# K and V products moved ahead of the Fourier projection, with the second transform step between them

## The chip, the cores and the metric

One Trainium2 chip; the same program runs on its 8 cores. Each core reads the whole input and computes an eighth of the grid's columns, with a halo. The metric is the device time of the slowest core in microseconds (us).

## The reference, cut to what is computed here

Both layers of the backbone are computed; the change touches the even layer alone: a modulated RMS norm, one input projection, an mLSTM branch of 4 heads (query, key, value, gates) and a Fourier branch of 4 channel groups.

```python
mod_x = jax.nn.silu(c) @ ada_w[l] + ada_b[l]
shift_x, scale_x, gate_x = jnp.split(mod_x[:, None, :], 3, axis=-1)
hx = _rmsnorm(x, norm_g[l]) * (1 + scale_x) + shift_x
...
p = h @ win
qk = jax.nn.silu(_short_conv(p[..., :2 * D_A], conv_qk))
k = _to_heads(qk[..., D_A:])
v = _to_heads(p[..., 2 * D_A:3 * D_A])
u_b = p[..., 5 * D_A:5 * D_A + D_B]
...
y = jnp.fft.fft2(ug, axes=(1, 3), norm='ortho').real
return jnp.einsum('btgc,gcd->btgd', y, fw.astype(f32)).reshape(B, T, D_B)
```

## The kernel before, in words

All matmuls of the even layer are products of float32 split into a high and a low part: `three` (lines 848 to 853) issues three matmuls for one product. A weight tile is 128x1024 float32 (512 KB). SyncE (SP) loads it into one of 4 ring slots (`load`, line 562; a slot is free when the product that used it is done), ScalarE (ACT) makes the high part `w_hi` (`highs_to`), GpSimd (POOL) the low part `w_lo` (`low_part`), and then TensorE (PE) may use it. The order of the tiles is that of `weight_tiles` (line 73). Every engine runs its own list of instructions in order; the lists are written by hand. PSUM has 8 banks, used as 4 pairs in turn by the list `jobs_a` (class `Ring`): a product can start when the pair that it takes has been read by the reader of four jobs before.

The stages of one execution, with their names:

- **Start** (0 to 82 us). The tokens `x_raw` are normalised and transposed into `hx`; the first step of the Fourier transform along the sequence (`st`) is computed and spilled to DRAM (`spill`, `st_scratch`, 16 stores of 46 rows each). PE multiplies the conditioning vector with the scale third of `ada_w` (8 tiles, `ada_buf`, L875).
- **Second step and modulation** (103 to 148 us). The spilled first step comes back in six planes (`load_spilled`, `v_raw`), each is split (`v_hi`, `v_lo`) and multiplied (the job `st2`), scaled by VectorE (DVE) into `xh_t` and split into `xh_hi`, `xh_lo`. Between them stand the shift third of `ada_w` (8 tiles, `ada_split`, L885 and L886), the turned rows of the scale (L893, 2 columns) and of the shift (L893, 4 columns), and the modulations by DVE.
- **Fourier projection** (148 to 235 us). Nine weight tiles (`w128`, `wa` and `wb` for 4 groups) against `xh`, the products of the channel transform with the group's weights (`cf`, L939) and the mix (`yb`). DVE folds two weight tiles into sum and difference (`fold`). Under it, in 8 parts (`h_part`), DVE and ACT make the modulated `h_hi`, `h_lo` of all 1280 tokens. `gx` and `gc` are the gates' products for tokens and context. The result `yb_out` goes to DRAM.
- **K and V** (234 to 474 us). For each of the 4 heads two key tiles (`kx`, `kc`) and two value tiles (`v`). DVE computes the gates' chain (gate values, sums of `ada_more` over 8 tiles `ada` into `acc`, convolution, scans, `natural`), all of it one after the other in its list. PE needs the sum `acc` at the job `mod2` (L929) behind the first head's keys, and the chain's end at `cols`. Four windows of tokens are modulated and spilled as `hw_scratch`. The tiles `k_t` and `v_tok` of the 4 heads stay in SBUF until the attention.
- **z_b, heads, output projection `wo`, odd layer** (475 to 968 us). `wo` uses 16 weight tiles; among their loads stand the last six `ada` tiles and the first of 28 double tiles (`w_two`, 1 MB each) for the odd layer (`load_late`).

The lines that set the order around the change:

```python
jobs_a = [("st2", g) for g in G_ORDER[0:3]] + [("shift",), ("st2", G_ORDER[3]), ("mods",)]
jobs_a += [("st2", g) for g in G_ORDER[4:]]
jobs_f += [("gx",), ("gc",), ("yb", GROUPS - 1)]
jobs_a += jobs_f
```

Of the kernel before, what the change touches and what calls it, by code (L numbers as in the profile page):

```python
# [17 lines left out]
F32 = mybir.dt.float32  # L18
# [4 lines left out]
P = 128  # L23
# [41 lines left out]

WO_STEPS = [(m, 0) for m in range(4)] + [(m, 1) for m in range(4)] + [(m, half) for m in range(4, KB) for half in range(2)]
# [6 lines left out]
def weight_tiles():  # L73

    t = [("w128",)]
    for g in range(GROUPS):
        t += [("wa", g), ("wb", g)]
    t += [("gates",)]
    for h in range(HEADS):
        t += [("k", 2 * h), ("k", 2 * h + 1), ("v", h, 0), ("v", h, 1)]  # L80
# [69 lines left out]
def program(nc, vec_in, x_tok, ctx_tok, win_tok, ada_w, tiles, fourier_w, xw_in, fg_in, ada_b1, tab_ident, tab1_in,  # L150
# [14 lines left out]
    with ExitStack() as stack:  # L165
# [84 lines left out]
        r = Region(HR, HR + size([P, KB, TA]))  # L250
        mod_row = r("mod_row", [4, D])
        v_hi = [r(f"v_hi{i}", [P, D], F32R) for i in range(2)]
        v_lo = [r(f"v_lo{i}", [P, D], F32R) for i in range(2)]
# [3 lines left out]
        IN_HR = NB_ADA - 2 * RING + 1  # L257
        ada_at = [r.at + i * size([P, D]) for i in range(IN_HR)] + [HR - (i + 2) * size([P, D]) for i in range(2 * RING - 1)]
        r.at += IN_HR * size([P, D])
# [4 lines left out]
        HIGH_FROM = 6  # L264
# [6 lines left out]
        r = Region(KV, KV + size([P, KB, 2, NW]) * 2)  # L271
        xh_hi = r("xh_hi", [P, KB, 2, NW], F32R)
        xh_lo = r("xh_lo", [P, KB, 2, NW], F32R)
        r = Region(second, KV_END)
        v_raw = [r(f"v_raw{i}", [P, D]) for i in range(3)]
        xh_t = [r(f"xh_t{i}", [P, 256, C4]) for i in range(2)]
        after_t = r.at
        fw = [r(f"fw{i}", [P, 2, DH]) for i in range(2)]
        ccs = [r(f"ccs{i}", [P, 2, 2, P]) for i in range(2)]
        yb_out = r("yb_out", [P, 2, NW])  # L280
        r = Region(second, after_t)
# [98 lines left out]
        yb_dram = nc.dram_tensor("yb_scratch", [GROUPS, P, 2, NW], F32)  # L380
# [7 lines left out]
        jobs_a = [("st2", g) for g in G_ORDER[0:3]] + [("shift",), ("st2", G_ORDER[3]), ("mods",)]  # L388
        jobs_a += [("st2", g) for g in G_ORDER[4:]]
# [3 lines left out]
        jobs_f += [("gx",), ("gc",), ("yb", GROUPS - 1)]  # L393
        jobs_a += jobs_f
        for h in range(HEADS):
            for m in (2 * h, 2 * h + 1):
                jobs_a += [("kx", m), ("kc", m)]
                if h == 0 and m == 1:
                    jobs_a += [("mod2", 0)]
                if h == 2:  # L400
                    jobs_a += [("trw", m - 2)]
            if h == 1:
                jobs_a += [("cols", 0), ("cols", 1), ("cols", 2)]
            jobs_a += [("v", h, n) for n in range(3)]
            if h == 1:
                jobs_a += [("trw", 0), ("trw", 1)]
        jobs_a += [("rows",)]
# [94 lines left out]
        vst_landed = [sem(f"vst_landed{i}") for i in range(3)]  # L502
        v_high, v_low, v_low_first = sem("v_high"), sem("v_low"), sem("v_low_first")
# [5 lines left out]
        yb_spilled = sem("yb_spilled")  # L509
# [7 lines left out]
        c_yb, em_set, c_sel = sem("c_yb"), sem("em_set"), sem("c_sel")  # L517
# [32 lines left out]

        H_AFTER = (2, 1, 1, 1, 1, 1, 1, 0)
# [10 lines left out]
        def _(sp):  # L562
# [52 lines left out]
            def load_spilled(at_g):  # L615
                if at_g == 3:
                    sp.wait_ge(v_low_first, 1)
                elif at_g > 3:
                    sp.wait_ge(v_low, at_g - 3)
# [1762 lines left out]
```

## Time and profile before

| | us |
|---|---|
| median of 3 runs | 984.36 |
| lowest and highest run | 966.83, 989.67 |
| the profiled execution's own time | 969.55 |
| its span on the slowest core (core 0) | 968.0 |
| spans of the 8 cores | 958.1 to 968.0 |

The span runs from the first to the last instruction of a core. PE is busy for 88% of it, DVE for 47%, ACT for 34%, POOL for 31%. Read it by stage: what an engine's idle time costs depends on whether PE waits behind it.

### The profile page before, as it was taken

The numbers are of one execution on the slowest core, as the hardware profiler recorded it, in microseconds if no ns is written. First come the engines' busy times: TensorE is split into PE (matmuls) and PEld (weight loads), VectorE is DVE, ScalarE is ACT, GpSimd is POOL, SyncE is SP. The second block draws the span as 40 slices with busy tenths as digits, with TensorE's granted clock in tenths as the row PEclk, the third lists the DMA queues.
The fourth block names the chain that finished last, engine by engine and source line by source line (L and its number), as shares of the span: only waits on it lengthen the run. The fifth ranks groups of instructions, "written<-read, shape, count | busy, mean of one in ns | idle before, by whom it ended". The sixth has DMA issues, their size and how long they took to land.

```text
span 968.0 us, 13519 instructions; the slowest of 8 cores (958.1 to 968.0 us)
## 1 busy us (share of the span) xinstructions
PE 853.2 (88%) x4970; PEld 730.4 (75%) x4970; DVE 459.2 (47%) x550; ACT 325.1 (34%) x485; POOL 295.4 (31%) x181
## 2 busy tenths in 40 slices
PE   3572787779899999999999999999998997789996
PEld 2220666778799998989999688796785897769973
DVE  5431485673493605514124246567459345487102
ACT  7510433451312252322335527254275221220001
POOL 2400144241000316222164724826429332400000
PEclk9786669999989999999999999999999988989998
DMA  7442922323501313231635114235133449758850
GB/s 246 128 132 78 308 90 87 104 73 105 174 1 46 109 46 90 63 93 41 245 115 189 43 41 138 84 89 173 44 99 132 156 130 266 281 189 299 290 175 22
DMA packets 44681, 126.21 MB, mean 130 GB/s; under 512 B 11768, under 2 KB 15608, under 8 KB 44360
## 3 DMA queue, kind: packets, MB, share of 16 engines
q1 hardware_dynamic: 35720, 120.56, 38.6%
q10 hardware_dynamic: 8896, 4.78, 1.7%
q8 instruction: 41, 0.67, 0.3%
q14 instruction: 24, 0.20, 0.1%
HBM read 115.50 MB, written 9.83 MB: 129 GB/s over the span
## 4 chain that ended last, share of the span: by engine, by line
PE 63%; DMA 9%; DVE 7%; SPq 5%; POOL 4%; DVEq 3%; issue 3%; ACT 3%; POOLq 2%; ACTq 1%
PE ps L851 15%; PE ps L852 14%; PE ps L853 14%; PE ps L1232 6%; DMA ada<-in_ada_w 4%; PE ps L1141 3%; POOL w_lo L485 3%; PE ps L1262 3%; SPq L604 3%; DMA st_scratch<-st 2%; DMA w_raw<-in_tiles 2%; PE ps L1148 2%; SPq L612 2%; DVE acc L1681 2%; POOLq L839 2%
## 5 line engine op out<-in xcount | busy, mean ns | idle before, releaser
L485 POOL TENSOR_TENSOR w_lo<-w_raw,w_hi 128x1024 fp32r<-128x1024 f32 x70 | 180.6, 2583 | 299.2 <-ACT w_hi L1287 296.1
L1287 ACT ACTIVATE w_hi<-w_raw 128x1024 fp32r<-128x1024 f32 x70 | 72.9, 1053 | 64.7 <-DMA w_raw<-in_tiles 50.9
L851 PE MATMUL ps<-w_hi,h_hi 128*128 128x256 f32 x320 | 91.7, 286 | 0.0
L852 PE MATMUL ps<-w_lo,h_hi 128*128 128x256 f32 x320 | 91.3, 285 | 0.0
L853 PE MATMUL ps<-w_hi,h_lo 128*128 128x256 f32 x320 | 91.3, 285 | 0.0
L851 PE MATMUL ps<-hw,w_hi 128*128 128x368 f32 (+1 forms) x256 | 87.7, 343 | 1.4 <-POOL w_lo L485 1.4
L852 PE MATMUL ps<-hw,w_hi 128*128 128x368 f32 (+1 forms) x256 | 86.4, 337 | 0.0
L853 PE MATMUL ps<-hw,w_lo 128*128 128x368 f32 (+1 forms) x256 | 86.3, 337 | 0.0
L851 PE MATMUL ps<-h_hi,w_hi 128*128 128x512 f32 (+1 forms) x216 | 77.3, 358 | 2.7 <-DVE h_lo L1819 2.7
L1141 PE MATMUL ps<-p_buf,v_tok 128*128 128x368 f32 (+7 forms) x320 | 74.4, 377 | 5.9 <-DVEq L2109 5.6
L852 PE MATMUL ps<-h_lo,w_hi 128*128 128x512 f32 (+1 forms) x216 | 77.2, 357 | 0.0
L853 PE MATMUL ps<-h_hi,w_lo 128*128 128x512 f32 (+1 forms) x216 | 77.0, 356 | 0.0
L1141 PEld LDWEIGHTS ps<-p_buf,v_tok 128*128 128x128 f32 x320 | 53.5, 190 | 30.2 <-issue 12.1
L1681 DVE SCALAR_TENSOR_TENSOR acc<-ada,c_silu,acc 128x1024 f32<-128x1024 f32 x28 | 49.7, 1773 | 29.1 <-DMA ada<-in_ada_w 26.4
L851 PEld LDWEIGHTS ps<-w_hi,h_hi 128*128 128x128 f32 x320 | 62.3, 195 | 0.1
L852 PEld LDWEIGHTS ps<-w_lo,h_hi 128*128 128x128 f32 x320 | 62.2, 195 | 0.0
L853 PEld LDWEIGHTS ps<-w_hi,h_lo 128*128 128x128 f32 x320 | 62.2, 195 | 0.0
L838 POOL TENSOR_TENSOR p_sum<-p_sum,p_buf 128x368 f32<-128x368 f32 (+7 forms) x72 | 55.3, 788 | 7.2 <-DVEq L2109 3.7
L1148 PE MATMUL ps<-q_t,k_t 128*128 128x368 f32 x160 | 56.2, 478 | 0.0
L851 PEld LDWEIGHTS ps<-hw,w_hi 128*128 128x128 f32 x256 | 48.3, 189 | 5.3 <-issue 5.2
L2107 DVE SCALAR_TENSOR_TENSOR p_buf<-ps,p_buf 128x368 f32<-128x368 f32 (+7 forms) x80 | 28.7, 400 | 49.5 <-PE ps L1148 39.6
L851 PE MATMUL ps<-y_hi,w_hi 128*128 128x368 f32 x112 | 40.0, 357 | 12.1 <-POOL w_lo L485 12.1
(302 smaller groups left out, 1757.9 us busy)
## 6 DMA issues: line engine op xcount, KB each, us to landing
w_raw<-in_tiles SPq DMA_DIRECT2D x74, 512.0 KB, 3.7
w_two<-in_tiles SPq DMA_DIRECT2D x28, 1024.0 KB, 5.8
ada<-in_ada_w SPq DMA_DIRECT2D x32, 512.0 KB, 5.1
ada_buf<-in_ada_w SPq DMA_DIRECT2D x16, 512.0 KB, 16.7
x_raw<-in_x_tok SPq DMA_DIRECT2D x8, 512.0 KB, 12.3
hw<-hw_scratch SPq DMA_DIRECT2D x2, 1600.0 KB, 7.7
st_scratch<-st SPq DMA_DIRECT2D x16, 184.0 KB
v_raw<-st_scratch SPq DMA_DIRECT2D x5, 512.0 KB, 7.5
```

The source lines that it names most:

```text
L485: return eng.tensor_tensor(w_lo[s][:], w_raw[s][:], w_hi[s][:].bitcast(F32), ALU.subtract).then_inc(w_low, 1)
L604: sp.dma_start(ada_buf[n % NB_ADA][:], ada_w[0, k * P:(k + 1) * P, part * D:(part + 1) * D]).then_inc(ada_landed[n % NB_ADA], 16)
L838: pool.tensor_tensor(p_sum[:, d, a:b], p_sum[:, d, a:b], part, ALU.add)
L851: pe.matmul(dst, ah, bh, start=start, stop=False)
L852: pe.matmul(dst, ah, bl, start=False, stop=False)
L853: return pe.matmul(dst, al, bh, start=False, stop=stop)
L1141: ins = pe.matmul(ps[2 + d][:, m, a:b], v_tok[h][:, j, m * P:(m + 1) * P], p_buf[n % PB][:, at_:at_ + b - a], start=(j == 0), stop=(j == N ...
L1148: ins = pe.matmul(dst[:, 0:NW], k_t[h][:, i, j * P:(j + 1) * P], q_t[:, i, :], start=(i == 0), stop=(i == 1))
L1232: ins = pe.matmul(dst[:, m * P:(m + 1) * P], two[:, m % 2, k * P:(k + 1) * P], src[:, k, :], start=(k == 0), stop=(k == KB - 1))
L1262: ins = pe.matmul(ps[3][:, half, :], y2[g % 2][:, m, :], src[:, m % 2, half * 512:half * 512 + 512], start=(g == 0 and m == 0), stop=(last ...
L1287: act.activation(dst[:], src[:], ACT.Copy).then_inc(w_high, 1)
L1681: ins = dve.scalar_tensor_tensor(acc[:], buf[:], col, acc[:], ALU.mult, ALU.add)
```

## The change

The order of the even layer is turned round. The spilled first step isn't read back at once: all 8 shift tiles of `ada_w` follow the scale tiles, `h` is made right behind in 8 parts with two buffers `h_t`, and PE computes the gates and the first key tile of head 2 together, part by part, as the parts of `h` come. The heads' keys and values follow in the order 2, 3, 0, 1. The six `st2` jobs stand behind V of head 0 and between the products of head 1, each plane scaled into `xh_raw`, which is split into `xh_hi`, `xh_lo` in 8 parts at the end. Then comes the Fourier projection, in the order `wa`, `cf`, `wb`, `w128`, then groups 1 to 3; its result stays in SBUF (`y`). As `xh_raw` and the buffers need space, only two heads' `k_t` and `v_tok` have a place: heads 2 and 3 are stored to `kt_scratch` and `vt_scratch` (2 tiles of 1280 KB for each head) and loaded back behind the last `z_b` weight. The five `load_late` calls among the `wo` loads are gone; those tiles are issued behind the last `wo` load. The arithmetic is the same.

```diff
@@ weight_tiles
-    t = [("w128",)]
-    for g in range(GROUPS):
+    t = [("gates",)]
+    for h in KV_ORDER:
+        t += [("k", 2 * h), ("k", 2 * h + 1), ("v", h, 0), ("v", h, 1)]
+    t += [("wa", 0), ("wb", 0), ("w128",)]
+    for g in range(1, GROUPS):
         t += [("wa", g), ("wb", g)]
...
@@ program, jobs
-    jobs_f = [("cf", 0), ("w128",), ("wa", 0), ("wb", 0)]
+    jobs_f = [("wa", 0), ("cf", 0), ("wb", 0), ("w128",)]
...
+        ST2_AT = {("kc", 2 * KV_ORDER[3]): 1, ("kc", 2 * KV_ORDER[3] + 1): 2}
+        ST2_AT.update({("v", KV_ORDER[2], 2): 0})
+        ST2_AT.update({("v", KV_ORDER[3], n): 3 + n for n in range(3)})
+        jobs_a = [("shift",), ("mods",), ("gx",), ("gc",)]
+        for pos, h in enumerate(KV_ORDER):
...
@@ sync
+            for n in range(more, 2 * KB):
+                load_ada(n)
...
+            spill_head(1)
+            load(("k", 2 * d))
+            for i in range(2):
+                sp.wait_ge(hw_spilled[i], 16 * NWT)
...
+            for at_g in range(2):
+                load_spilled(at_g)
...
+            RA.wait(sp, ("st2", G_ORDER[-1]))
+            load(("w128",))
...
+            for m in range(RING, KB):
                 load(("zb", m))
...
+            for i in range(2):
+                sp.dma_start(k_t[2 + i][:], kt_dram[i]).then_inc(kv_back, 16)
+                sp.dma_start(v_tok[2 + i][:], vt_dram[i]).then_inc(kv_back, 16)
             for i in range(RING):
                 load(TILES[TI[("q", 0)] + i])
...
-                if b >= first + 5 and late < RING_LATE - RING:
-                    load_late(late)
-                    late += 1
@@ tensor
+            for k in range(KB):
+                pe.wait_ge(h_low, k + 1)
+                c = slice(k * P, (k + 1) * P)
+                for at_w, x, ctx in ((sg, start[0], start[1]), (sk, start[2], start[3])):
...
@@ scalar
+                    if pos == 2 and n == 1:
+                        for at_g in range(2):
+                            v_split(at_g)
...
+            for k in range(KB):
+
+                act.wait_ge(xh_scaled, FG)
+                act.activation(xh_hi[:, k], xh_raw[:, k], ACT.Copy).then_inc(xh_high, 1)
@@ vector
+                elif job[0] == "w128":
...
+                    column_128(0).then_inc(RA.out(job), 1)
+                    fold(1)
```

What stands on an engine is shown at three places. **TensorE behind the turned shift rows**, before: the last two `st2` planes and `cf` of group 0, then the Fourier tiles (`tab` is the transform's table, `fw` and `ccs` the group's weights and the channel transform; in brackets the semaphores waited for).

```order
L893 MATMUL ps<-ident,mod_row 128x4 [waits pair_free1,pair_free3]
L893 MATMUL ps<-ident,mod_row 128x4 x7
L851 MATMUL ps<-tab_1_57,v_hi_118 128x128 [waits pair_free2,v_low]
L851 MATMUL ps<-tab_1_57,v_hi_119 128x128 [waits pair_free3,v_low]
L939 MATMUL ps<-fw_155,ccs_157 128x256 [waits pair_free0,c_fw0]
L851 MATMUL ps<-xh_hi,w_hi_65 128x368 [waits pair_free1,xh_low,w_low]
L851 MATMUL ps<-xh_hi,w_lo_72 128x368 [waits pair_free2,xh_low,w_low]
```

The same place now: the gates (`w_hi_65`) and the first keys (`w_hi_70`) part by part, then the second key tile, which takes the pair of `gx`, and the `mod2` columns.

```order
L913 MATMUL ps<-ident,mod_row 128x4 [waits pair_free0]
L913 MATMUL ps<-ident,mod_row 128x4 x7
L871 MATMUL ps<-h_hi,w_hi_65 128x512 [waits pair_free0,pair_free1,w_low,h_low]
L871 MATMUL ps<-h_hi,w_hi_70 128x512
L871 MATMUL ps<-h_hi,w_hi_65 128x512 [waits h_low]
L871 MATMUL ps<-h_hi,w_hi_75 128x512 [waits pair_free2,w_low]
L871 MATMUL ps<-h_hi,w_hi_75 128x256 [waits pair_free3,w_low]
L949 MATMUL ps<-ones,acc_185 128x2 [waits pair_free0,acc_done]
L871 MATMUL ps<-w_hi_80,h_hi 128x256 [waits w_low,pair_free1]
```

What moved: the Fourier work is gone from between the shift and the gates, and one key tile instead of two stands between the gates and `mod2`. **TensorE at the Fourier projection**, now: the first tile `wa` waits for `xh_low` part by part; then `cf`, `wb` (`w_hi_75`), `w128` (`w_hi_80`) and `wa` of group 1 (`w_lo_67`).

```order
L871 MATMUL ps<-xh_hi,w_lo_72 128x368 [waits pair_free2,w_low,xh_low]
L871 MATMUL ps<-xh_hi,w_lo_72 128x368 [waits xh_low]
L959 MATMUL ps<-fw_154,ccs_156 128x256 [waits pair_free3,c_fw0]
L871 MATMUL ps<-xh_hi,w_hi_75 128x368 [waits pair_free0,w_low]
L871 MATMUL ps<-xh_hi,w_hi_80 128x368 [waits pair_free1,w_low]
L871 MATMUL ps<-xh_hi,w_lo_67 128x368 [waits pair_free2,w_low]
```

What moved: `w128` stood first and now stands directly ahead of `wa` of group 1; `wb` of group 0 stood there before. **SyncE at the last `z_b` weights**, before, from the loads of the Fourier result (`y_f`) to the last `z_b` weight; the first query weight comes next:

```order
L713 DMA y_f<-yb_scratch 128x736 x4
L568 DMA w_raw_76<-in_tiles 128x1024 [waits proj_done]
L568 DMA w_raw_81<-in_tiles 128x1024 [waits proj_done]
L568 DMA w_raw_66<-in_tiles 128x1024 [waits proj_done]
L568 DMA w_raw_71<-in_tiles 128x1024 [waits proj_done]
```

The same place now, from the last `z_b` weight to the first two query weights:

```order
L578 DMA w_raw_71<-in_tiles 128x1024 [waits proj_done]
L728 DMA k_t_91<-kt_scratch 128x2560
L729 DMA v_tok_92<-vt_scratch 128x2560
L728 DMA k_t_93<-kt_scratch 128x2560
L729 DMA v_tok_94<-vt_scratch 128x2560
L578 DMA w_raw_76<-in_tiles 128x1024 [waits proj_done]
L578 DMA w_raw_81<-in_tiles 128x1024 [waits proj_done]
```

What moved: four loads of 1280 KB stand ahead of the first query weight, and the four loads of `yb_scratch` are gone.

## Rows read from the trace of the kernel before

**Rows 1.** The page: PE's busy time; its granted clock in 40 slices.

```profile
PE 853.2 (88%) x4970; PEld 730.4 (75%) x4970; DVE 459.2 (47%) x550; ACT 325.1 (34%) x485; POOL 295.4 (31%) x181
PEclk9786669999989999999999999999999988989998
```

**Rows 2.** PE's waits, 0 to 145 us: total, times, longest.

```profile
PE ps L851 <- DVE v_lo L1750: 20.4, 1, 20.4
PE ps L893 <- ACT mod_row L1394: 4.3, 1, 4.3
```

**Rows 3.** PE's waits, 145 to 475 us.

```profile
PE ps L851 <- POOL w_hi L483: 10.6, 4, 3.4
PE ps L929 <- DVEq L1861: 3.8, 1, 3.8
PE ps L851 <- DVE u_lo L1844: 2.8, 1, 2.8
PE ps L851 <- DVE h_lo L1819: 2.7, 1, 2.7
```

**Rows 4.** PE's waits, 475 to 968 us.

```profile
PE ps L851 <- POOL w_lo L485: 13.5, 6, 6.2
```

**Rows 5.** Chain that ended last, 60 to 104 us: start, us, what.

```profile
72.17 22.32 DMA st_scratch<-st
94.61 5.45 DMA v_raw<-st_scratch
```

**Rows 6.** ACT's timeline, 60 to 190 us: start, us, instruction [idle before <- releaser].

```profile
86.18 1.06 ACT L1364 ACTIVATE ada_hi<-ada_buf 128x1024 fp32r<-128x1024 f32 x1 [19.46 <-DMA ada_buf<-in_ada_w]
87.46 1.06 ACT L1364 ACTIVATE ada_hi<-ada_buf 128x1024 fp32r<-128x1024 f32 x1 [0.22 <-DMA ada_buf<-in_ada_w]
```

**Rows 7.** Windows: stretch and length, busy us of PE, PEld, DVE, ACT, POOL, clock, DMA share, GB/s.

```profile
102.68:115.80 13.12, 13.12 (x61) 11.78 (x62) 6.28 (x8) 6.18 (x7) 4.73 (x2) 0.50 1.01 304
116.72:119.34 2.62, 2.62 (x25) 2.62 (x24) 2.42 (x3) 2.48 (x3) 0.00 (x0) 1.00 0.97 357
193.45:197.60 4.15, 4.15 (x26) 4.05 (x24) 3.92 (x6) 0.86 (x1) 0.00 (x0) 1.00 0.00 0
265.72:268.90 3.18, 3.18 (x16) 3.18 (x17) 2.94 (x5) 0.00 (x0) 0.00 (x0) 0.54 0.01 5
299.65:474.98 175.33, 175.33 (x1244) 163.51 (x1242) 59.33 (x51) 52.81 (x63) 44.94 (x20) 1.00 0.28 84
359.12:372.99 13.87, 13.87 (x76) 11.97 (x74) 3.75 (x3) 2.60 (x3) 9.23 (x5) 1.00 0.42 133
388.12:416.99 28.87, 28.87 (x244) 28.87 (x243) 12.94 (x11) 9.21 (x10) 6.13 (x3) 1.00 0.30 76
```

**Rows 8.** DVE's timeline, 60 to 300 us.

```profile
144.04 1.23 DVE L1786 TENSOR_TENSOR xh_t<-ps,gain 128x1024 f32<-128x1024 f32 x1 [2.22 <-PE ps L853]
234.75 1.12 DVE L1875 MEMSET g_s<- 64x1280 f32 x1 [16.02 <-PE ps L853]
264.25 1.28 DVE L1681 SCALAR_TENSOR_TENSOR acc<-ada,c_silu,acc 128x1024 f32<-128x1024 f32 x1 [2.73 <-DMA ada<-in_ada_w]
298.91 0.17 DVE L1727 TENSOR_TENSOR mod<-ps,vec 128x8 f32<-128x8 f32 x1 [0.19 <-issue]
```

**Rows 9.** Timeline, 156 to 167.2 us: the wait for `wa` of group 1.

```profile
159.14 0.48 ACT L1421 ACTIVATE u_hi<-ps 128x368 fp32r<-128x368 f32 x1 [5.26 <-PE ps L853]
166.42 0.41 PE L851 MATMUL ps<-xh_hi,w_lo 128*128 128x368 f32 x1 [3.38 <-POOL w_hi L483]
```

**Rows 10.** ACT's timeline, 225 to 475 us: the last window's store.

```profile
410.70 0.52 ACTq L1466 DMA_DIRECT2D hw_scratch<-wt_lo  x1
```

**Rows 11.** The view of DMA issues: count, KB each, median us to landing.

```profile
hw_scratch<-wt_lo ACTq DMA_DIRECT2D x4, 400.0 KB, 5.3
```

**Rows 12.** Chain that ended last, whole span, in the `wo` stage.

```profile
803.00 15.92 DMA ada<-in_ada_w
```

**Rows 13.** ACT's timeline, 795 to 840 us.

```profile
811.05 1.06 ACT L1287 ACTIVATE w_hi<-w_raw 128x1024 fp32r<-128x1024 f32 x1 [10.67 <-DMA w_raw<-in_tiles]
```

More of the change, by code:

```diff
@@ L964, in _ @@
                 ins.then_inc(RA.done, 1)
-                if at_g == 1:
-                    pe.wait_ge(mod_read, 1)
-                    pair_s = RA.slot(("shift",))
-                    for n in range(KB, KB + 2):
-                        ada_split(n, pair_s)
-                if at_g == 3:
-                    pair = RA.take(pe, ("mods",))
-                    RA.read(pe, ("shift",))
-                    turn_rows(pair[:, 0, :], 4).then_inc(RA.done, 1)
             def of_x(half):
@@ L1050, in _, with plane @@
                     ins.then_inc(RA.done, 1)
-                if h == 1:
+                    second_step(("v", h, n))
+                if pos == 1:
                     for n in range(2):
                         turn_window(n)
+            for job in jobs_f:
+                if job[0] == "cf":
+                    mix(job[1])
+                    continue
+                pair = RA.take(pe, job)
+                if job[0] in ("w128", "wa", "wb"):
+                    ri = 1 if job[0] == "wb" else 0
+                    def plane(k):
+                        if job == ("wa", 0):
+                            pe.wait_ge(xh_low, k + 1)
+                        return xh_hi[:, k, ri, :]
+                    ins = project(pair[:, 0, 0:NW], job, (plane, lambda k: xh_lo[:, k, ri, :]))
+                else:
+                    g = job[1]
+                    RA.read(pe, ("cf", g))
+                    RA.read(pe, ("wa", g))
+                    RA.read(pe, ("wb", g))
+                    if g == 0:
+                        RA.read(pe, ("w128",))
+                    for m in range(2):
+                        c = slice(m * P, (m + 1) * P)
+                        for i in range(2):
+                            ins = three(pair[:, m, 0:NW], cf_hi[:, i, c], cf_lo[:, i, c], u_hi[:, g % 2, i, :],
+                                        u_lo[:, g % 2, i, :], i == 0, i == 1)
+                ins.then_inc(RA.done, 1)
             pair = RA.take(pe, ("rows",))
@@ L1445, in _ @@
-            assert done_h == KB
+            for n in range(KB + 4, 2 * KB):
+                ada_high_of(n)
+            pair = RA.wait(act, ("shift",))
+            act.wait_ge(row_done, 1)
+            act.activation(mod_row[:], flat(pair[0:4]), ACT.Copy).then_inc(RA.out(("shift",)), 1)
+            highs_to(TI[("k", 2 * KV_ORDER[0])])
+            for k in range(KB):
+                act.wait_ge(ht_done, k + 1)
+                act.activation(h_hi[:, k, :], h_t[k % 2][:], ACT.Copy).then_inc(h_high, 1)
@@ new lines, in _, with scale_plane @@
+            h_raw(0)
+            for k in range(KB):
+                if k + 1 < KB:
+                    h_raw(k + 1)
+                dve.wait_ge(h_high, k + 1)
+                dve.tensor_tensor(h_lo[:, k, :], h_t[k % 2][:], h_hi[:, k, :].bitcast(F32), ALU.subtract).then_inc(h_low, 1)
+                dve.drain()
+            for i in range(2):
+                dve.tensor_scalar(sd[:, i, :], mod[:, SHIFT0, :], vec[:, D_VAL + i:D_VAL + i + 1], None, ALU.mult)
+            def scale_plane(at_g):
@@ L1872, in _ @@
             px, pc = RA.wait(dve, ("gx",)), RA.wait(dve, ("gc",))
-            RA.wait(dve, ("yb", GROUPS - 1))
+            for i in range(3):
+                dve.wait_ge(st1_spilled[i], 32 * len(range(i, NCX, 3)))
             dve.memset(g_s[:], 1.0)
```

636 lines of the change are left out of this document (296 added, 340 removed).

## The prediction

> **What bounds the kernel now.** I read the page first: TensorE is busy for 853.2 of 968.0 us and its granted clock is below full in the first quarter and hardly anywhere else [rows 1]. So the span is TensorE's work, plus its idle time, plus what the low clock adds, and each must be placed. The waits of the engine say where it idles: 20.4 us for the first plane of the second step and 4.3 us for the shift row [rows 2]; between 145 and 475 us 10.6 us for the folded weights, and 3.8, 2.8 and 2.7 us for the sum `acc`, `u_lo` and the first `h` [rows 3]; later 13.5 us for low parts of weights, 6.2 us of it in one wait [rows 4]. The windows give unit prices: a key tile (`kx` and `kc`) takes 13.87 us, a head's values 28.87, a Fourier weight 4.15, a plane of `st2` 2.62 at full clock, and the clock was at half, 1.2 GHz, for the 13.1 us behind the 20.4 us of idleness [rows 7]. From the second head's keys to `z_b`, 175.33 us, the engine never stops [rows 7]. In that tight stretch nothing can be won; the change can only win ahead of it.
>
> **Ahead of the gates.** The first-step stores hold up everything behind them: the last was issued at 72.17 and landed 22.32 us later, at 94.49; only then was `v_raw` loaded [rows 5]. The scale row's chain doesn't need it. Two `ada_buf` tiles that stand in the same queue among the stores were ready for ACT 1.28 us apart [rows 6]. So I let the six remaining shift tiles, now issued at 72.5 and not at 96, pass right behind the last store, at 95.8 to 102.2. ACT splits the first four ahead of the scale row: 98.1, the row 99.1, PE's turn 100.3, DVE's modulation 100.6. Eight splits at half clock, 1.7 us each, end at 114.2; the row, the turn, the modulation, two parts of `h_t`, `h_hi` and `h_lo` with 0.2 us at each handover bring the first `h_low` to about 123.
> The Trainium skill (DMA: Bandwidth & Descriptors, on why a DMA increments its semaphore by 16) says that a store runs on the largest number of engines up to 16 that divides its slowest dimension: two for 46 rows. The 22 us of queue agree with it; were the stores spread over 16 engines, the tiles would be there 15 us sooner and the sum would be 980.
>
> **Gates to the second head: the step that costs.** Gates and first keys together are 27.7 us of PE's work (2 x 13.87); DVE makes a part of `h` in about 3.0 us, less than PE's 3.5, so PE sets the pace, with about 4 us for half clock at the start. The gates are done about 1.8 us ahead of the end: 123 + 27.7 + 4 - 1.8 = 153. There DVE's chain starts. Before, it ran from 234.75 to 298.91, plus 0.2: 64.4 us, of which the sum `acc` is done 30.8 us after its start (264.25 + 1.28) [rows 8]. It is all in DVE's own list or waits for tiles through two buffers, and none of it is shortened. Before, PE had two key tiles, `yb`, the columns and the values over it: 2.1 + 27.7 + 3.2 + 28.9 = 62 us, and waited 3.8. Now one key tile stands between: PE waits about 9 us for the pair of `gx`, does 13.9, and waits again until 153 + 31 = 184 for `acc`. Behind it, `mod2` takes 3.2 us, as in its row at a clock of 0.54 [rows 7], the values 28.9, half clock 3.5: the second head's keys start at 220, where they started at 299.65. The new idleness here is about 17 us; bounds are 14 (clock back at once) and 22.
>
> **To the last plane.** The next 117.6 us are as before (299.5 to 417.1, value products to the end of the third head). Now `st2` needs the planes, whose buffers lie where the windows were. The last window's store is issued at 410.70 and lands 5.3 us later [rows 10, 11], 116.5 after the second head's start; SP then loads (5.45 us [rows 5]), ACT splits (1.06), POOL makes the low part (2.4): 126 against 117.6, so 8.4 us of idleness and 3 at half clock. ACT and SP are held by this wait too, but behind them stand only the last evacuation of that head and the keys' second tile, which aren't due for 14 us. Bounds 2 and 14. Then six planes at 2.65 and a head at 2 x 13.87 + 28.87 = 56.6 run without a gap, as each plane is loaded, split and read a product ahead: 220 + 126 + 15.9 + 56.6 + 3 = 421.5.
>
> **The Fourier projection.** Before, 4.5 us passed from the last plane's scaling at 144.04 to the first product at 148.59 [rows 8], for one piece; for an eighth I take 4.1. The other seven low parts follow at 0.9 us, and PE, partly at half clock, ends the first tile at 11.8 instead of 4.2. `cf`, `wb`, `w128` end at 23.2 with 1.5 us for the clock. Then the order costs: `fold(1)` now follows `w128` with nothing between. Before, the path from a product's end (about 159) over `u_hi`, `u_lo`, fold, `w_lo` and POOL to PE was 7.3 us [rows 9], of which `wb` hid 4.15 and 3.38 were waited. Now all of it is bare, with one more copy on ACT and one on DVE: 8.6. The rest: six tiles 24.9, three `yb` 6.3 (12 matmuls each, half of a tile's 24), three `cf` 5.2, 3.5 for half clock, 2.4 for the last `yb` (gates covered it before), `yb` 2.1, `rows` 1.6: 23.2 + 8.6 + 46 = 77.8. No further stall for folds: DVE has no `h` parts here now, and 8 us of `yb`, `cf`, `wb` cover 7.3. `z_b` starts at 421.5 + 77.8 = 499, against 474.98: +24.
>
> **Behind it.** (1) Two `z_b` weights more are loaded ahead: -1.4. (2) Heads 2 and 3 come back: 5.24 MB. The queue moved 304 GB/s when full [rows 7], so 17.2 us. Issued when the fourth `z_b` product is read at 16.6, behind the eighth weight, they end at 37.5 and the first query weight lands at 39.3; ACT and POOL make it 43, and PE wants it at 33.5: 9.5 us, and 3 for half clock. Bounds: 0, if they slip between weights, and 15. (3) The `load_late` calls are gone from the `wo` stage. There `ada` took 15.92 us to land [rows 12] and ACT waited 10.67 us for a weight [rows 13], with 1 MB tiles in between; these carry nearly all of the 13.5 us of [rows 4] but the 1.4. Without them each product's 4.2 us has 1 MB to move, 3.5 us at 304 GB/s, so I give back 10 of 12 us. The double tiles start 17 us ahead of the end of `wo` and need 3.5 us each, as PE uses them every 3.6: nothing is lost there. Bounds 4 and 12. The stores of heads 2 and 3 (5.2 MB) run where the DMA share was 0.28 [rows 7]: nothing.
> For the way back the Trainium skill (DMA: Bandwidth & Descriptors, Specifications) gives 358 GB/s of HBM for a core: an estimate from it is 14.6 us and the sum 992. No row of a full queue shows more than 357 over 3 us.
>
> **Sum.** 24 - 1.4 + 12.5 - 10 = +25 on 969.55, the profiled execution's own time: **995 us**, 2.6% more. That execution is 1.5% below the median of the runs shown, 984.36, which reach 989.67; I take this into the upper end.
>
> **The rivals.**
> *TensorE-bound, faster.* The work alone from 123 is 27.7 + 13.9 + 3.2 + 28.9 for the first head, 170 for three more, 16 for the planes, 53 for the Fourier projection (nine tiles, four `yb`, four `cf`) and 8 for transposes and `rows`: 321 us. If PE never waited, `z_b` would start at 448 with 4 us of half clock, 27 sooner than before, and the time be 969.55 - 27 - 1.4 - 10 + 12.5 = 944. The mechanism is DVE's chain: it would have to fit under one key tile and one head's values, 46 us, where it took 64.4 in this trace. It decides if, with the second-step and fold waits, less than 6 us are waited in all. For it: DVE is busy for 47% only. Against it: 64.4 us back to back, no part of it removed. Chance 0.08.
> *Half of the waits fall away.* If the heads' way back and the window's wait both cost nothing (their lower bounds, 12.5 and 10), the time is 972; with one of them, 983. Both hang on 5 us landings that could be quicker. Chance 0.28 for 950 to 989.
> *The late tiles don't give back.* If the six `ada` tiles alone keep `wo` waiting, +6 to +10: 1001 to 1005; the same size if the half-clock stretches last twice as long. It is part of slower, 0.2 of its 0.64.
>
> **Chances.** Over 2% faster 0.08, within 2% (950 to 989, about what a measurement of this kernel can tell from no change) 0.28, over 2% slower 0.64. The likeliest case's own range is 986 to 1006. For 8 in 10 I go down to 972, the second rival's full case, and up to 1013, which adds 0.8% of the spread of the runs shown to the third rival.
>
> **What would show it.** Right: the first gates' product near 123; a PE wait of about 9 us for the pair of `gx` and one of about 8 for `acc`; a wait of 6 to 10 us for POOL's `v_lo` ahead of the first plane; one of 8 to 9 us for the folded `w_hi` of group 1; one of about 10 us at the first query weight; the waits for `w_lo` in `wo` below 4 us; `z_b` near 499. Wrong: `z_b` starting below 475, a chain on DVE far shorter than 64 us, or `wo` still waiting 12 us.

## The result and the profile after

The changed kernel takes 987.31 us (median of 4, 985.71 to 1075.78); the kernel before, beside it, 976.22 (966.83 to 989.67). The ratio of comparable executions is 1.020, interval 1.017 to 1.0229: slower, but whether by more or less than 2% the interval leaves open. The profiled executions are 987.69 and 969.55 us: +18.1 (1.9%), where +25 was forecast. Where some cores ran at a lower granted clock than the others, an execution is left out of a ratio; so I also give the span of each execution's fastest core below, which is too long itself where all eight cores had the lower clock (most executions of e3 and e4, two of e1's four, one of e2's and of e5's).

The page of the changed kernel (core 6, its slowest; before, it was core 0), busy time and granted clock, against [rows 1]:

```profile
PE 854.1 (87%) x4970; PEld 729.3 (74%) x4970; DVE 451.2 (46%) x551; ACT 325.7 (33%) x487; POOL 293.2 (30%) x182
...
PEclk9795697799999979998998999999999999989998
```

TensorE's work is the same to 1 us (853.2, 854.1). What was added is idleness: 132.0 us of the span, where it was 114.8. The waits of PE from 130 to 470 us, against [rows 3]: total, times, longest.

```profile
PE ps L871 <- POOL w_hi L495: 8.3, 1, 8.3
PE ps L871 <- POOL v_lo L814: 7.8, 1, 7.8
PE ps L871 <- DVEq L1867: 7.5, 1, 7.5
PE ps L871 <- POOL w_lo L497: 5.1, 1, 5.1
PE ps L871 <- DVE xh_lo L1976: 3.7, 1, 3.7
PE ps L949 <- DVEq L1836: 3.5, 1, 3.5
```

470 to 560 us, and from there to the end, against [rows 4]:

```profile
PE ps L871 <- POOL w_lo L497: 9.4, 1, 9.4
PE ps L871 <- DVE u_lo L1972: 2.4, 1, 2.4
...
PE ps L1178 <- DVEq L2129: 5.6, 9, 1.3
PE ps L1269 <- ACT own L1671: 3.5, 5, 2.6
```

Behind 560 us no wait for `w_lo` is left: the 12.1 us of the `wo` stage are gone (the other 1.4 of [rows 4] stood at a `z_b` weight).

The other seven cores wait alike for `w_hi` (8.3), the pair of `gx` (7.5) and `xh_lo` (3.7). They wait 6.4 to 8.6 us for `v_lo`, 2.9 to 4.5 for `acc` and 5.5 to 8.9 at the first query weight. The wait for `w_lo` ahead of 470 us is 2.8 to 7.0 on cores 1, 3 and 5, whose spans are 980.9 to 984.0 us, and 0.4 or less on cores 0, 2, 4 and 7, with 969.1 to 974.3. So the slowest core isn't a typical one.

Windows of the changed kernel (stretch and length, busy us of PE, PEld, DVE, ACT, POOL, clock, DMA share, GB/s): gates and first keys; the first head's second key; the turn of `acc`; its values; the second head's keys to the third head's end.

```profile
121.81:152.40 30.59, 30.58 (x144) 25.49 (x144) 22.89 (x23) 9.55 (x8) 5.48 (x2) 0.91 0.03 8
159.88:176.23 16.35, 16.35 (x72) 13.59 (x72) 7.56 (x7) 4.84 (x4) 0.00 (x0) 0.85 0.56 165
179.73:183.13 3.40, 3.40 (x16) 3.40 (x17) 3.17 (x5) 0.00 (x0) 0.00 (x0) 0.50 0.11 41
183.13:214.60 31.47, 31.47 (x242) 31.47 (x243) 27.33 (x36) 6.50 (x7) 2.40 (x1) 0.91 0.00 1
214.44:338.80 124.36, 119.26 (x828) 111.11 (x826) 43.73 (x39) 39.15 (x47) 35.35 (x16) 0.99 0.43 112
```

Behind each wait the clock is at half, 1.2 GHz, or only partly back: a key tile takes 16.35 us and not the 13.87 of [rows 7], and the turn of `acc` is a wait of 3.5 us and then 3.4 us of work at half clock (3.18 at 0.54 before).

One wait had not been forecast, the 5.1 us for `w_lo`. ACT's timeline shows a store of the window, and DVE's what waited for it:

```profile
281.73 0.52 ACTq L1431 DMA_DIRECT2D hw_scratch<-wt_lo  x1
```

```profile
298.21 0.99 DVE L1947 TENSOR_TENSOR wt_lo<-w_t,wt_hi 128x800 fp32r<-128x800 f32 x1 [15.40 <-DMA hw_scratch<-wt_lo]
```

The store issued at 281.73 landed 16.4 us later (5.3 in [rows 11]). On the four cores with a wait of 0.4 us or less for `w_lo`, DVE waited 9.8 to 10.6 us for it; on the other four 13.1 to 17.3. SP's timeline names what was under way, the second head's spill:

```profile
274.06 0.33 SPq L638 DMA_DIRECT2D kt_scratch<-k_t  x1
274.44 1.08 SPq L639 DMA_DIRECT2D vt_scratch<-v_tok  x1
```

### The profile page after: what moved, and what is told of

Read it like the earlier page. It is cut to its first block, busy times and chain, and to the rows that moved or that the text cites. A ratio compares the mean times of both kernels' runs of the same rounds, so it can differ in the third digit from the quotient of the medians.

```text
span 986.1 us, 13491 instructions; the slowest of 8 cores (969.1 to 986.1 us)
## 1 busy us (share of the span) xinstructions
PE 854.1 (87%) x4970; PEld 729.3 (74%) x4970; DVE 451.2 (46%) x551; ACT 325.7 (33%) x487; POOL 293.2 (30%) x182
## 4 chain that ended last, share of the span: by engine, by line
PE 65%; DMA 11%; DVE 9%; SPq 5%; DVEq 3%; issue 3%; ACT 3%; POOL 1%; ACTq 1%; POOLq 0%
PE ps L871 15%; PE ps L872 14%; PE ps L873 14%; PE ps L1269 6%; PE ps L1178 3%; DMA ada<-in_ada_w 3%; SPq L614 3%; PE ps L1299 3%; DVE acc L1702 3%; DMA ada_buf<-in_ada_w 2%; DMA hw_scratch<-wt_lo 2%; DMA w_raw<-in_tiles 2%; PE ps L1185 2%; SPq L622 2%; PE ps L1282 1%
## 5 line engine op out<-in xcount | busy, mean ns | idle before, releaser
L497 POOL TENSOR_TENSOR w_lo<-w_raw,w_hi 128x1024 fp32r<-128x1024 f32 x70 | 175.9, 2517 | 354.3 <-ACT w_hi L1324 350.7
L871 PE MATMUL ps<-h_hi,w_hi 128*128 128x512 f32 (+1 forms) x216 | 79.9, 370 | 16.2 <-DVE h_lo L1799 8.7
L1324 ACT ACTIVATE w_hi<-w_raw 128x1024 fp32r<-128x1024 f32 x70 | 72.8, 1053 | 49.0 <-DMA w_raw<-in_tiles 48.9
L872 PE MATMUL ps<-h_lo,w_hi 128*128 128x512 f32 (+1 forms) x216 | 79.2, 367 | 0.0
L1702 DVE SCALAR_TENSOR_TENSOR acc<-ada,c_silu,acc 128x1024 f32<-128x1024 f32 x28 | 54.6, 1951 | 19.0 <-DMA ada<-in_ada_w 16.3
L871 PEld LDWEIGHTS ps<-h_hi,w_hi 128*128 128x128 f32 x216 | 42.6, 197 | 22.8 <-issue 16.4
L871 PEld LDWEIGHTS ps<-hw,w_hi 128*128 128x128 f32 x256 | 48.8, 191 | 13.1 <-issue 12.9
## 6 DMA issues: line engine op xcount, KB each, us to landing
hw<-hw_scratch SPq DMA_DIRECT2D x2, 1600.0 KB, 11.8
```

Of the source, the lines that this page charges most:

```text
L497: return eng.tensor_tensor(w_lo[s][:], w_raw[s][:], w_hi[s][:].bitcast(F32), ALU.subtract).then_inc(w_low, 1)
L871: pe.matmul(dst, ah, bh, start=start, stop=False)
L872: pe.matmul(dst, ah, bl, start=False, stop=False)
L1324: act.activation(dst[:], src[:], ACT.Copy).then_inc(w_high, 1)
L1702: ins = dve.scalar_tensor_tensor(acc[:], buf[:], col, acc[:], ALU.mult, ALU.add)
```

## The experiments

| kernel | median us | ratio to before, interval | fastest core, median | before's, same session |
|---|---|---|---|---|
| after (first chip) | 987.31 | 1.020 (1.017, 1.0229) | 966.8 | - |
| e1 before, no late loads | 979.86 | - | 954.0 | 956.8 |
| e2 after, late loads back | 1023.89 | - | 986.2 | 956.8 |
| e3 queries first | 1005.06 | 1.0228 (1.0132, 1.0324) | 986.2 | 956.8 |
| e4 spill late | 994.30 | 1.0194 (1.0123, 1.0266) | 981.2 | 956.8 |
| e5 after again | 997.23 | - | 970.4 | 958.1 |
| e6 reload later | 983.81 | 1.0137 (1.0105, 1.0169) | 960.7 | 958.1 |
| e7 spill late, window early | 993.86 | 1.0205 (1.0173, 1.0238) | 971.4 | 958.1 |
| e8 fold early | 988.29 | 1.0194 (1.0161, 1.0227) | 963.0 | 958.1 |
| e9 key pair first | 1002.00 | 1.0181 (1.0098, 1.0265) | 973.5 | 959.7 |
| e10 planes one job later | 998.78 | - | 956.3 | 959.7 |
| e11 all mends | 973.93 | 0.9942 (0.9900, 0.9984) | 947.5 | 959.7 |
| e12 = e1 in five rounds | 985.53 | 0.9933 (0.9867, 1.0000) | 946.8 | 959.7 |

The kernel before had medians of 976.84 us beside e1 to e4, 970.62 beside e5 to e8 and 989.28 beside e9 to e12. In the profiles the fastest core has little or none of the wait for `w_lo`, so this column says little of that term.

The theory: the change moves work ahead of chains on DVE, ACT, POOL and the DMA queues that don't move with it, each wait has its own cause, and they outweigh what the `wo` stage gives back. The rivals stand with each run.

**The late loads, alone (e1, e12) and undone (e2).**

```
 # e1, e12, in the kernel before:
-                if b >= first + 5 and late < RING_LATE - RING:
-                    load_late(late)
-                    late += 1
 # e2, in the changed kernel: the same three lines put back
```

> The kernel before, with one part of the change alone: the loads of late weight pairs are taken out of the wo loop (they follow behind it). Theory: the 12 us of waits for w_lo in the wo stage come from the queue of the weights, where 2 MB of late pairs stand between the wo tiles; without them these waits vanish and the kernel takes 9 to 12 us less than before (about 958, ratio 0.988 to 0.991). Rival 1: the wo waits vanish in the changed kernel for another reason (a higher or lower clock, other neighbours), and here they stay: ratio 1.000. Rival 2: the waits go, but the late weights now come too late for the last stage, whose wait for w_two grows by as much: ratio 0.998 to 1.002.

> The kernel before without the loads of late pairs in the wo loop once more, in five rounds, since the first time left no undisturbed comparison. Theory: ratio 0.986 to 0.990 (the undisturbed cores of the first look had spans of 947 to 954 where those of before had 954 to 968). Rival: 0.998 to 1.002.

> The changed kernel with the loads of late pairs put back into the wo loop. Theory: 10 to 12 us of waits for w_lo come back in the wo stage and the time is 997 to 999, ratio to before 1.030 to 1.033; the rest of the change, moving K and V up with the spill, is then worth +30 by itself. Rival: in the changed kernel the wo stage has no waits even with them, the time stays at 987 (1.020).

PE's waits in e12, core 7, 475 to 900 us, and in e2, core 4, 700 to 900 us:

```profile
PE ps L848 <- POOL w_lo L485: 1.4, 1, 1.4
```

```profile
PE ps L874 <- POOL w_lo L497: 8.6, 5, 2.9
```

The 13.5 us of [rows 4] are 1.4 without the late loads, which is the wait at the `z_b` weight, and 8.6 are back with them. e1 has no ratio; in two of its four executions the fastest core took 946.5 us, against 956.8. e12 has a ratio of 0.9933, a smaller gain than the 0.986 to 0.990 expected, and its interval ends at 1.000; its fastest cores are 12.9 us quicker (959.7 - 946.8). So the waits of 12 us go by this edit alone and need nothing of the rest of the change; on the slowest core some 6 us of it are seen. e2 has no ratio, and the waits settle it: 8.6 us came back of the 10 to 12 expected.

**The way back of two heads (e3, e6).**

```
 # e3: behind the four query loads; e6: behind head 0's tiles, ahead of its wait for pv_done
-            for i in range(2):
-                sp.dma_start(k_t[2 + i][:], kt_dram[i]).then_inc(kv_back, 16)
-                sp.dma_start(v_tok[2 + i][:], vt_dram[i]).then_inc(kv_back, 16)
             for i in range(RING):
                 load(TILES[TI[("q", 0)] + i])
```

> The changed kernel with the loads of the four first query tiles issued ahead of the four reloads of the spilled K and V (5 MB less in front of them). Theory: the 9.4 us wait of the first query product for w_lo is a queue of transfers, so it goes to 0 to 1 and the time falls by 8 to 9 us (978.5, ratio 1.011). Rival 1: the first attention product then waits for k_t and v_tok instead (heads are taken 0 first, whose keys are among those kept on chip, so 0 is expected; if the kept ones are the other two the wait appears there at 10 to 15 us and nothing is won). Rival 2: the wait is bound by the tiles' split on ACT and POOL, and stays above 6.

> The changed kernel with the four reloads of the spilled K and V moved from ahead of the first query tiles to behind all the weight loads of head 0's stage (head 2 is the first that reads them). With the reloads between the fourth and the fifth tile the wait of 9.4 only moved to the fifth tile and was 12.5. Theory: the cost is the transfer queue, 5 MB ahead of whichever tile comes next; behind head 0's tiles the queue has slack, so both waits are 0 to 2 and the time is 8 to 10 us less than the changed kernel on this chip. Rival: the reloads then hold the tiles of head 1 and cost 5 to 10 there as a wait for w_lo between 600 and 700 us.

PE's waits in e3, 500 to 600 us; then e6, 480 to 720 us:

```profile
PE ps L871 <- POOL w_lo L497: 12.5, 1, 12.5
```

```profile
PE ps L871 <- DVE u_lo L1972: 2.4, 1, 2.4
```

Neither side of e3 was right: the wait at the first query product went, and none came for `k_t`, but the fifth tile, now behind the reloads, waited 12.5 us instead of 9.4. Behind all of head 0's tiles (e6) both are 0, no wait for `w_lo` takes their place up to 720 us, the ratio is 1.0137, and the fastest cores are 9.7 us quicker than e5's (8.0 without e5's execution whose fastest core took 982.9). The queue was the cause, and the first user is head 2. e3's time shows no gain: its ratio is 1.0228.

**The first plane (e4, e7, e10).**

```
 # e4, e7: spill_head(1) moved from ahead of load(("k", 2 * d)) to behind load(("k", 2 * d + 1))
 # e7, ACT: the last window part ahead of the third head's value copies
-                    if pos == 2 and n == 0:
-                        window_high(3)
+                if pos == 2:
+                    window_high(3)
 # e10: planes 0..3 behind kc(d0), kc(d1), v(d,0), v(d,1), and 4 and 5 behind v(d,2);
 #      DVE: conv(6), scale_plane(0), conv(7), scale_plane(1)
```

> The changed kernel with the second head's spill (2.5 MB) moved from 274 us to behind the reads of the first two spilled blocks at about 340 us. In the changed kernel the window's store hw_scratch<-wt_lo issued at 281.73 took 16.4 us beside that spill; all others took 4 to 6. Theory: this contention delays the window's chain on DVE, ACT and POOL, and through POOL's order also the low part of V's second tile: with the spill gone from there the store takes 5 to 6 us, the 5.1 us wait of the third head's values for w_lo goes to 0 to 1, and the wait for the first plane stays at 5 to 8 (its last window part is released by the values' copy in ACT's order, which moves up by as much as PE). Time 5 to 6 us less (982, ratio 1.014). Rival 1: POOL's order alone, with the window parts paced by PE's transposes, holds the low part: the wait of 5.1 stays. Rival 2: the moved spill now delays the spilled blocks' reads or the weights behind it, and 5 us or more come back as a wait for v_lo or w_lo near 350 to 380.

> The changed kernel with the second spill moved behind the first two spilled blocks (as in e4) and with ACT's last window part ahead of its copies of the third head's values, not behind the first of them. Theory: the wait for the first plane (5.5 to 7.8 so far) is set by ACT's order, for the last store of the window was issued only after the first values' copy; the store now goes out 10 to 16 us earlier, the plane's wait is 0 to 1 and the time is 5 to 7 us less than the changed kernel. Rival 1: the last window part is held by the stores before it (8 us each beside other traffic), and 3 to 5 of the wait stay. Rival 2: ACT now holds the values' pair back, and PE waits for a pair by 2 to 5 us instead.

> The changed kernel with the second transform step of the first plane one job later: behind the fourth head's first key tile instead of behind the third head's values, and so on (the last two planes follow the last values). Theory: the window's chain (values of the third head at 309 to 338 us, ready at 339 to 347) is only 5 to 11 us late, and a key tile is 13.9 us of PE, so the wait for v_lo goes to 0 to 1, the stretch at half clock behind it (0.66 to 0.8 granted from 340 to 360) goes too: 8 to 12 us less at the first plane. The last plane now comes with nothing behind it, 2 to 4 us of that are given back before the Fourier products. Net 5 to 9 us less than the changed kernel. Rival: the conv of DVE, now ahead of the plane's scaling, or the two planes in one job, cost 5 or more at the last planes, net 0.

e5 is the changed kernel beside e7. PE's waits, 200 to 400 us, core 0 of e5, then core 0 of e7:

```profile
PE ps L871 <- POOL v_lo L814: 10.8, 1, 10.8
PE ps L871 <- POOL w_lo L497: 2.0, 1, 2.0
```

```profile
PE ps L871 <- POOL v_lo L814: 10.4, 1, 10.4
```

The wait for `w_lo` was 2.0 to 4.4 us on four cores of e5 (0, 1, 3 and 5) and is on no core of e4 and e7: the crowded queue did cause it. But no time was won (971.4 against 970.4, and e4's ratio of 1.0194 has an interval from 1.0123 to 1.0266 where 1.014 was expected): PE comes to the plane earlier and waits there, 7.8 to 10.7 us on cores 0 to 3 of e7. e7's expectation fell; the chain that ended last on its core 0 tells why:

```profile
293.78 2.91 DVE k_t L1885
...
319.85 0.86 ACT wt_hi L1426
320.87 1.00 DVE wt_lo L1947
321.94 8.80 DMA hw_scratch<-wt_lo
330.97 4.73 DMA v_raw<-st_scratch
335.79 1.06 ACT v_hi L1382
336.98 2.35 POOL v_lo L814
```

The window's parts stand behind the convolutions on DVE and the Silu on ACT that waits for them (318.67), so the last part starts at 319.85, and having the value copy (1.0 us) behind it and not ahead wins next to nothing; that is Rival 1 in kind, but the cause is the order of work, and the 8.80 us of the store only add to it. Putting the planes a job later (e10) goes around the chain. Core 0, PE's waits from 130 to 480 us; and the window from 300 to 400 us:

```profile
PE ps L870 <- POOL w_hi L494: 8.3, 1, 8.3
PE ps L870 <- DVEq L1868: 7.5, 1, 7.5
PE ps L870 <- DVE xh_lo L1977: 3.7, 1, 3.7
PE ps L948 <- DVEq L1837: 3.3, 1, 3.3
```

```profile
300.00:400.00 100.00, 100.00 (x760) 96.20 (x760) 32.93 (x31) 28.79 (x31) 32.23 (x15) 1.00 0.22 74
```

On this core PE doesn't stop and the clock stays full, 2.4 GHz, where core 6 of the changed kernel had 0.66 between 340 and 360 us. The wait for the plane is gone on all eight cores. The wait for `w_lo` is not; core 1, 200 to 310 us:

```profile
PE ps L870 <- POOL w_lo L496: 6.7, 1, 6.7
```

Core 3 has 6.1. The spans of these two are 971.2 and 970.3 us, those of cores 0 and 2, with 0.2 or less, 956.8 and 956.2. The last planes give back nothing: the wait for `xh_lo` stays 3.7. The fastest cores are 3.4 us below before's, where e5's are 12.3 above. That is 15.7 us, or 14.0 without e5's 982.9, and more than the 5 to 9 expected. On e5's fastest core the wait for the plane was 5.9 us; the low clock behind it was worth some us more, and the rest isn't placed. e10 has no ratio, and its median lies above that of the kernel before beside it (998.78 against 989.28): the missing wait is shown on every core, the gain on the fastest cores alone.

**The fold (e8).**

```
 # DVE: fold(1) in the job of ("wb", 0) and not of ("w128",)
+                    if i == 1 and g == 0:
+                        fold(1)
 # ACT: highs_to(TI[("wb", 1)]) in the same job
```

> The changed kernel with the fold of the second group's two weight tiles on DVE right behind the second tile of the first group, instead of behind the tile of the 129th row, and ACT's high part of it ahead of that tile's copy. Theory: the 8.3 us wait of the second group is the chain fold (2.4), w_lo on ACT (1.1), w_hi and w_lo on POOL (2.4 and 2.4) from the moment the row's tile is read; started 4 to 5 us earlier it leaves 3 to 4.5 of the wait and the time is 4 to 5 us less. Rival: the second group's tile lands only then (its slot is freed by the first tile, loaded at 434 us), the fold waits for it and less than 2 us are won.

PE's waits, 400 to 480 us:

```profile
PE ps L871 <- POOL w_hi L495: 5.1, 2, 3.3
```

The wait of 8.3 became 3.3, with 1.8 at the next group: 3.2 us won on this core, up to 5.0 on cores without the 1.8, of the 4 to 5 expected. The ratio of 1.0194 doesn't tell it from the changed kernel's 1.020. The fastest cores are 7.4 us quicker than e5's, more than this wait can give; what the rest is, no run shows.

**The start of the first head (e9).**

```
-        jobs_a = [("shift",), ("mods",), ("gx",), ("gc",)]
+        jobs_a = [("shift",), ("mods",), ("kx", 2 * KV_ORDER[0]), ("kc", 2 * KV_ORDER[0]), ("gx",), ("gc",)]
 # PE: the first key's product ahead of the gates' in each k; mod2(0) behind the first head's values
```

> The changed kernel with the first key tile's pairs taken and finished ahead of the gates' pairs (so that the next key tile waits for a pair that ACT reads, not for the one that DVE reads last), and the product that turns the accumulated gate row moved from between the first head's keys to behind its values. Theory: the wait for the pair of gx (7.5 us in every run) and the wait for the accumulator (1.3 to 4.5) go to 0 to 2 together; the stretch at half clock behind them (160 to 176 us) goes or shrinks, worth 3 to 8 more. Time 10 to 15 us less than the changed kernel (975 to 980, ratio 1.007 to 1.012). Rival 1: the waits go, and what was won is given back at the wait for the first plane, which the window's chain on DVE and ACT sets: it grows from 5 to 10 us to 15 or more, since PE arrives earlier and the chain does not; ratio 1.015 or more. Rival 2: DVE's gate chain, finished later by a tile, makes the gate rows late, a new wait of 5 at their transposes.

Core 0: PE's waits, 130 to 300 us; then DVE's timeline, the first row of its chain and the last of its convolution; ACT's behind it:

```profile
PE ps L872 <- ACT v_tok L1463: 16.1, 1, 16.1
PE ps L872 <- ACT cb L1444: 3.4, 1, 3.4
```

```profile
149.52 1.12 DVE L1852 MEMSET g_s<- 64x1280 f32 x1 [7.12 <-PE ps L874]
...
209.91 0.48 DVE L1886 SCALAR_TENSOR_TENSOR k_t<-cbc,vec,k_t 128x256 f32<-128x256 f32 x1
```

```profile
210.51 1.27 ACT L1453 ACTIVATE k_t<-k_t 128x1280 f32<-128x1280 f32 x1 [23.63 <-DVEq L1887]
211.69 2.40 ACT L1463 ACTIVATE v_tok<-ps 128x1024 f32<-128x1024 f32 x3
```

The two waits went as expected, the time did not: the ratio is 1.0181 and the fastest cores, at 973.5, are no quicker than e5's. That the gain would be given back was Rival 1, but it named the first plane as the place; its wait on core 0 is 6.3 us (6.4 to 8.6 in the changed kernel). Instead PE waited 3.4 and 16.1 us and began the second head's keys at 212.95, where the changed kernel began at 214.44. ACT stands at the Silu of the second key tile, that waits for DVE's second convolution, which stands behind the whole gate chain, and behind the Silu stand the copies of V that free PE's pairs. The chain takes 60.9 us from the gates' end (149.52 to 210.39).

In the changed kernel the same chain holds the second head back by another pair: four jobs ahead of its first keys stands `mod2`, whose pair DVE reads last of all. Its core 6:

```profile
212.85 0.17 DVE L1748 TENSOR_TENSOR mod<-ps,vec 128x8 f32<-128x8 f32 x1 [0.19 <-issue]
```

PE came there at 214.44, 1.4 us later, by its own path through the two waits. So taking those waits away could give 1.4 us and no more before the chain's end took over, in this order and in e9's; a third order was not run.

**The changed kernel again, and all mends (e5, e11).** e11 has e6, e8, e9 and e10, and on POOL `low_to(("v", c, 1))` ahead of `window(2)`.

> The changed kernel itself, on the same chip and beside the same runs of the kernel before as the three kernels that follow, since the granted clock of the stretch from 200 to 320 us differed from chip to chip (9 in the first profile of the changed kernel, 8 in all three variants measured after it). Theory: ratio 1.017 to 1.023 as measured, and its waits again: pair of gx 7.5, first plane 5 to 8, w_hi of the second group 8.3, first query product 9.4, none in the wo stage. Rival: the 5.1 us wait of the third head's values for w_lo, which no variant so far had, is one execution's: then it is absent here too, and the wait for the first plane is 5.5 to 6.5.

> The changed kernel with every mend at once: the reloads of K and V behind head 0's tiles, the fold a tile earlier, the first key tile's pairs ahead of the gates' with the gate row's turn behind the values, the low part of V's second tile ahead of the third window part on POOL, and the planes one job later. Theory: the waits are separate, each with its own cause, and their sum is won: 9.4 + 4 + 11 + 3 + 7 = 34 us less than the changed kernel, 955 (ratio 0.983 to 0.989 to before). Rival 1: they share one budget, the DVE and ACT chains up to the last plane, and of 34 us only the 9.4 and 4 behind it and some 5 of the rest remain: 970 (1.000). Rival 2: denser work of PE makes the granted clock fall (0.81 for 110 us was seen on some cores of most of these runs, with 8 to 10 us more span), and the slowest core gives 10 us back: 965 (0.997).

On its slowest core e5 has the waits of the first profile: 7.5, 8.3, 3.7, 9.4 at the first query weight and 9.4 at the first plane, but 1.3 for `acc`. The wait for `w_lo` comes and goes from core to core, so it wasn't one execution's alone. e5 has no ratio, so the 1.017 to 1.023 expected stays untested. e11, core 0, PE's waits, 130 to 560 us:

```profile
PE ps L871 <- ACT v_tok L1464: 13.4, 1, 13.4
PE ps L871 <- DVE xh_lo L1979: 3.7, 1, 3.7
PE ps L871 <- ACT cb L1445: 3.4, 1, 3.4
PE ps L871 <- POOL w_hi L495: 3.3, 1, 3.3
```

e11 is faster than the kernel before by 0.6%: 0.9942, interval 0.9900 to 0.9984, where 0.983 to 0.989 was expected; its fastest cores are 12.2 us quicker. Of the 34 us expected against the changed kernel 21 to 25 came (970.4 - 947.5 on the fastest cores, 968.7 without e5's 982.9; 1.020 - 0.9942 by the ratios). The waits for the plane, the query weight and most of the fold's went together, as separate ones do; those at the start did not, where e9's edit takes 11 and adds 17. A kernel with all mends but that one was not run. Nor does e11 beat e12, the kernel before with three lines less (947.5 and 946.8).

## Why the prediction was right in direction and 7 us too high

The time lies in the range, and slower was right; the sum was 995 against 987.69. Whether the likeliest class, slower by over 2% (0.64), came out is open: 987.69 is 1.9% over 969.55, inside the 950 to 989 to which 0.28 was given, and the ratio's interval, 1.017 to 1.0229, lies on both sides of 2%. By its steps:

- **Ahead of the gates: right.** First `h_low` product at 121.81 (about 123 forecast).
- **The second head's start: 220 forecast, 214.44 measured; the path was right, the one beside it was left out.** PE was to wait 9 us for `gx` and then until 184 for `acc`; it waited 7.5 and 3.5, and `acc` was ready at 179.7. DVE's chain began 1.7 us earlier (151.25) and reached its sum in 28.3 us instead of 31, which is 4.3 of the 5.6 us. Behind it 34.7 us passed instead of 35.6. (By the forecast's own times the wait for `acc` comes to 6 us, not the "about 8" of its list.) The whole chain, forecast at 64.4 us, took 61.8 (151.25 to 213.02). The step used it only up to its sum, though by its own figures the end would have come at 217.4, just ahead of PE; it did come 1.4 us ahead, and e9 showed that it binds as soon as the two waits go.
- **To the last plane: 201.5 forecast, 209.2 measured.** The wait for the first plane was forecast as 8.4 and was 7.8 (3.8 to 10.8 on the cores of e4 and e5). The parts of that path differ: the window's last store took 6.9 us and not 5.3, the landing of `v_raw`, 5.45 taken from another place, was 3.7. Missing was the 5.1 us for `w_lo`: the step "the stores of heads 2 and 3 run where the DMA share was 0.28: nothing" failed, since an average over 175 us hid that the spill meets the window's stores. The other 2.6 us weren't taken apart; behind the plane's wait the clock was 0.66 for 20 us, for which 3 us were allowed.
- **The Fourier projection: 77.8 forecast, 72.8 measured.** Start 4.1 and 3.7, wait for the fold 8.6 and 8.3, last `yb` 2.4 and 2.4, no other fold stall: as said. The first tile ended 10.3 us after the last plane and not 11.8, and the allowances for half clock were too large.
- **`z_b` at 499 forecast, 496.46 measured:** the misses of -5.6, +7.7 and -5.0 mostly cancel. That the +21.5 looks like the forecast +24 is partly luck.
- **Behind it: +1.1 forecast, -3.4 measured.** The reload's wait was 9.5 and 9.4 (5.5 to 8.9 on the other cores). The `wo` stage gave back its 12.1 us and not 10, and the 1.4 at the `z_b` weight went as forecast. The term that was wrong is the 3 us for half clock behind the reload: PE's busy time behind `z_b`'s start is 460.3 us before and 460.1 now. The clock was 0.67 and 0.81 from 530 to 550 us, but before it had been 0.66 from 810 to 820, behind the 6.2 us wait that is gone. Other small waits are 0.7 longer; with that the waits alone, 23.9 before and 20.5 now, make the -3.4.
- **The rivals.** TensorE-bound needed a chain under 46 us; it was 61.8. That half of the waits fall away (972 to 983) did not happen by itself, though the time lies in the class that was given to it; e6 and e10 show that both named waits can be mended by order alone. That the late tiles don't give back fell: no wait for `w_lo` is left in `wo`.

The rule of the Trainium skill cited for the first-step stores (DMA: Bandwidth & Descriptors, on the number of engines a store runs on) stays as it was: no run here spread those stores, so its 980 is untried.

## What to carry to other kernels

When work is moved forward, follow the whole chain of the engines that it leaves behind, to its last instruction and to everything that stands behind that in each engine's order; removing a wait ahead of that chain's end wins only as much as PE came behind that end (1.4 us here, and 7.5 + 3.5 us of waiting became 19.5). A transfer that nobody needs soon belongs behind all that is needed first, not behind one of them (9.4, then 12.5, then 0), and a DMA share averaged over a stage doesn't say that two bursts won't meet. Try a change's small parts alone: here three deleted lines on the old kernel did as much as all mends together on the new one.

## What the runs showed of the hardware

**A granted clock of 0.81.** Windows from 190 to 300 us of e5, core 0 and core 6, the same code and the same length:

```profile
190.00:300.00 110.00, 110.00 (x764) 102.21 (x763) 46.55 (x57) 31.61 (x38) 26.97 (x14) 1.00 0.42 112
```

```profile
190.00:300.00 110.00, 110.00 (x689) 102.86 (x689) 38.64 (x46) 30.97 (x38) 22.01 (x10) 0.81 0.36 101
```

Core 6 does 689 matmuls where core 0 does 764. The 0.81 was the same in every 10 us slice from 190 to 290 us, and in the profiled executions it came on cores two by two: 6 and 7 in e5, 4 and 5 in e6, all but 2 and 3 in e8, all but 4 and 5 in e2. The Trainium skill (TensorE: Matmul & The Clock Gate, Part 1) tells of a third state of 13/16, 0.8125, by a peak-current limit; the size agrees. It says that the limit takes the whole die; here cores 4 and 5 had 1.00 beside 6 and 7 at 0.81, so the measurement decides for pairs. It isn't a cause of the change's time: in the first profile of the changed kernel all eight cores had 1.00 from 200 to 290 us. Whether this kernel meets it more often than the one before is open.

**A busy POOL beside DVE.** In the changed kernel, core 6, DVE's convolution; then POOL's mask of the window and its low part:

```profile
303.06 2.86 DVE L1885 SCALAR_TENSOR_TENSOR k_t<-cb,vec,k_t 128x1024 f32<-128x1024 f32 x1
...
308.49 1.28 DVE L1885 SCALAR_TENSOR_TENSOR k_t<-cb,vec,k_t 128x1024 f32<-128x1024 f32 x1
```

```profile
302.98 1.87 POOL L826 TENSOR_TENSOR w_t<-w_t,wmask 128x800 f32<-128x800 f32 x1
304.80 3.32 POOL L497 TENSOR_TENSOR w_lo<-w_raw,w_hi 128x1024 fp32r<-128x1024 f32 x1
```

The same operation takes 2.86 us while POOL works (up to 308.12) and 1.28 when it doesn't. The Trainium skill (SBUF — State Buffer, Who interferes with whom) says that DVE and GpSimd share one port pair as an exclusive lock, and that a DVE instruction with two SBUF inputs contends for it with a GpSimd instruction that reads SBUF; the longer time agrees with it. These stretched convolutions lie in the chain that makes the first plane late.
